# Hybrid attention and RWKV-7 block: the recurrent state kept relative to the middle of its next chunk

## The chip, the cores and the metric

The kernel runs on the 8 cores of one Trainium2 chip. The time is the device time in microseconds of the slowest core, from one launch. Each core computes the output of its own tile of 128 tokens; for the recurrence it walks through all tiles up to its own (zeros stand ahead of the first ones, so that every core does the same amount of work).

## What is computed

```python
h = rms_norm(x, attn_norm_g);  z = h @ w_in
A = sliding_window_attention(q, k, v, sinks)          # window 128, 8 heads
def step(S, inp):                                     # RWKV-7, per head a 64x64 state S
    rt, wt, kt, vt, at, bt = inp                      # at = -kk, bt = kk * a
    sa = S @ at
    S = S * wt + outer(sa, bt) + outer(vt, kt)        # wt: decay of each key channel
    return S, S @ rt
x = x + concat([A, group_norm_and_gate(y)]) @ w_out
x = x + relu(rms_norm(x) @ w_up)**2 @ w_down
out = rms_norm(x, final_norm_g)
```

SEQ = 1024, D_MODEL = 1024, 8 RWKV heads of 64, D_FF = 4096, everything in float32.

## The kernel before, in words

The program has three stages. In the first (to about 158 us) the cores load x, normalise it and compute the projections `unit(n)`; every matmul with weights is made of three float32r passes. The second stage (to about 405 us) is the recurrence over `TILES` = 8 tiles of 128 tokens, each cut into two chunks of 64; the attention of the own tile is laid between the work of the last tile. The third stage is the output projection and the MLP in 72 pieces.

The recurrence of a tile t is chunked. The log decay is summed along a chunk (`cs`, a scan of VectorE) and is then taken relative to the chunk's middle, position 31: `dm = cs - cs[31]`. From it come `e2 = exp(+dm)` on the keys' side, `e1 = exp(-dm)` on the queries' side (for the own tile alone), `pm = exp(-cs[31])`, the decay from the chunk's start to its middle, `pe = exp(-dm[63])`, from its middle to its end, and `pc = pm * pe`, over the whole chunk, 8 numbers in each of 128 partitions (4 pairs of heads by 2 chunks). `at`, `bt`, `kt`, `rt` are the scaled vectors relative to the middle. The state is kept at the chunk boundary, so step `hats` makes second copies that are relative to it: `ah = at * pm` for the reading of the state, `bh = bt * pe` (stored in `dm`) and `kh = kt * pe` (stored in `e2`) for its update, and `rq = rt * pm` for the output of the own tile.

The steps by their names and lines (`TT_` is a helper, so VectorE's tensor_tensor instructions all carry L1057 and GpSimd's L839; ScalarE's activations all carry L493, TensorE's plain products L1445, its transposes L1368):

- `lab`, `lak`: products of `bt` and of `kt` with `at` within a chunk; `li`, `y1` to `y5`, `z1` to `z5`: the inverse of a triangular 64x64 matrix by doubling, with VectorE masking (`IY`), ScalarE copying (`X`) and VectorE transposing (`XT`, at the end `TT`); `y5` is copied to `IYL` (L1170), which `z5` reads.
- `tr_b`, `tr_k`: TensorE's transposes of `dm` (= bh) and `e2` (= kh); ScalarE copies them to `B_tok`, `K_tok`. `tr_v` the same for v.
- `lakv`, `as0`, `u0`, `kv0`, `bu0` and, for the second chunk, `as1`, `u1`, `kv1`, `bu1`: the walk over the state. GpSimd first makes `S_dec = state * pc` (L913 on), TensorE adds the update in a PSUM bank, and VectorE makes the next `state = bank + S_dec` in one instruction of 128x256 (`new_state`, L1186).
- For the following tile: `lora`, `ssq`, `cum` (with the instructions `xw` L1084 and the scan `cs` L1087 on VectorE), `mid` (`dm`), `exps` (ScalarE's `pm`, `pe`, `e2`; GpSimd's `xw` and then `pc`), `dpe` (GpSimd's `aa<-aa,kk`), `abk` (GpSimd's `bt`; VectorE's `kt` and `at` L1116), `hats`; GpSimd's `kk<-zT,vecs` belongs to step `tanh` of the tile after that.

All engines follow one table that was written by hand: `FIRST` (tile 0, mixed with the last projections), `ITERATION` seven times, `ITERATION_LAST` and `TAIL`. In `ITERATION` an entry's number is its distance to the loop's tile: `("bu1", -1)` works on the tile before, `("exps", 1)` on the tile after. Each engine executes its own part of every step in the order of this table, and waits on semaphores (`need(name, n)`: the n-th instruction of that name has ended). So in one iteration of the loop three tiles are in work, and the steps stand in this order:

```python
... ("rnT", 1), ("mid", 1), ("y3", 0), ("as1", -1), ("kv1", -1), ("rx", 1), ("z3", 0), ("exps", 1),
("u1", -1), ("y4", 0), ("dpe", 1), ("bu1", -1), ("abk", 1), ("z4", 0), ("y5", 0), ("hats", 1), ("tr_v", 1),
("z5", 0), ("tr_b", 1), ("gs", 1), ("tanh", 2),   # then lab, lak, tr_k of the next iteration
```

Of the kernel before, what the change touches and what calls it, by code (L numbers as in the profile page):

```python
# [83 lines left out]
    ("dpe", 1), ("bu1", -1), ("abk", 1), ("z4", 0), ("y5", 0), ("hats", 1), ("tr_v", 1), ("z5", 0), ("tr_b", 1),  # L84
# [15 lines left out]
OWN_STEPS = ("gs", "bonus")  # L100
# [74 lines left out]
def build(nc, x, x_own_in, w_units, w_rest, vec, sinks, far, w2a2, g2, ln_w, ln_b, g_final, out):  # L175
    with ExitStack() as ctx:
# [68 lines left out]
        at, rt, bt, kt = (r(n, block) for n in ("at", "rt", "bt", "kt"))  # L245
# [487 lines left out]
        def _(pool):  # L733
# [169 lines left out]
            def hats(t):  # L903
                need("bt", t + 1)
                need("pe", t + 1)
                TT_(per_chunk(dm[:]), per_chunk(bt[:]), spread(pe_[t % 2][:], CHUNK)).then_inc(done["bh"], 1)
                if t == OWN:
                    need("rt", 1)
                    need("k2", TILES)
                    TT_(e1[:], zo[:, 0:PAIRS, :], k2[:]).then_inc(done["rk"], 1)  # L910
                    TT_(per_chunk(rq[:]), per_chunk(rt[:]), spread(pm[t % 2][:], CHUNK)).then_inc(done["rq"], 1)

            def decayed(c):  # L913
                def state_decayed(t):
# [3 lines left out]
                    need("pc", t + 1)  # L918
# [40 lines left out]
        def _(dve):  # L959
# [225 lines left out]
            def bu(c):  # L1185
                def new_state(t):  # L1186
# [648 lines left out]
```

## Time and profile before

| | us |
|---|---|
| median of 2 runs | 539.81 (537.12 and 542.51) |
| the profiled execution | 537.96 |
| its span on the slowest core, core 3 | 536.2 |
| spans of the other cores | 528.6 to 535.5 |
| busy in core 3's span: TensorE, VectorE, GpSimd, ScalarE | 481.7, 378.1, 250.6, 225.9 |

The profiled execution has 1.76 us around its span. Starts are counted from the span's first instruction. "Busy" is the time in which an engine executes an instruction, its waits for a shared resource within an instruction included. The chain of waits goes back from the last instruction to whatever released each one; in a row of the timeline, what stands in brackets is the idle time ahead of the instruction and what ended it.

### The profile page before, as it was taken

Reading aid. Unit: us, or ns where it says so; the run is one execution under the profiler, and the core shown is the slowest. Engines: PE = TensorE matmul, PEld = TensorE weight load, DVE = VectorE, ACT = ScalarE, POOL = GpSimd, SP = SyncE. Lnnn points to the kernel's source line nnn. Section 1 sums busy time; section 2 is a strip of 40 time slices with the busy share of each in tenths; the row PEclk is TensorE's granted clock in tenths of the full one; section 3 lists DMA queues with packets and bytes.
Section 4 is the critical chain, followed back from the end, with each engine's and each line's share of the span. In section 5 each row is a group of like instructions: output and inputs, shape, how many; then the busy total and the mean of one; then the engine's idle time right before and its main releaser. Section 6 shows DMA issues by size and latency. Waiting matters only on the chain.

```text
span 536.2 us, 14444 instructions; the slowest of 8 cores (528.6 to 536.2 us)
## 1 busy us (share of the span) xinstructions
PE 481.7 (90%) x6096; PEld 414.1 (77%) x6096; DVE 378.1 (70%) x530; ACT 225.9 (42%) x401; POOL 250.6 (47%) x222
## 2 busy tenths in 40 slices
PE   3899999999969898989898989899997799799884
PEld 3678888888968797979797979789876577577753
DVE  3836256438896987777888777756337789988993
ACT  3750010003432444444444434416414587586762
POOL 5868834114592545353545353802013355555552
PEclk9999999999989997979898979769998799999998
DMA  8991221112521000000000000100132699999951
GB/s 229 290 281 64 80 78 40 54 65 78 160 77 42 3 4 2 4 3 2 4 2 4 3 2 4 42 2 4 41 119 80 196 239 329 342 320 297 345 205 39
DMA packets 16047, 56.01 MB, mean 104 GB/s; under 512 B 2160, under 2 KB 2160, under 8 KB 15984
## 3 DMA queue, kind: packets, MB, share of 16 engines
q1 hardware_dynamic: 15984, 55.09, 32.4%
q8 instruction: 49, 0.80, 0.6%
q14 instruction: 14, 0.11, 0.1%
HBM read 54.56 MB, written 0.52 MB: 103 GB/s over the span
## 4 chain that ended last, share of the span: by engine, by line
PE 63%; DVE 19%; issue 7%; ACT 4%; POOL 4%; DMA 1%; POOLq 0%; SPq 0%; DVEq 0%; ACTq 0%
PE bank L1445 18%; PE bank L1396 17%; DVE w_lo L1057 8%; PE bank L1368 4%; PE bank L1401 4%; PE bank L1707 4%; PE bank L1710 3%; PE bank L1704 3%; PE bank L1651 2%; PE bank L1616 2%; ACT w_hi L493 2%; PE bank L1664 2%; PE bank L1641 1%; DVE XT L1182 1%; DMA w_raw<-in_x 1%
## 5 line engine op out<-in xcount | busy, mean ns | idle before, releaser
L1057 DVE TENSOR_TENSOR w_lo<-w_raw,w_hi 128x1024 fp32r<-128x1024 f32 x48 | 88.9, 1892 | 13.3 <-ACT w_hi L493 13.3
L839 POOL TENSOR_TENSOR w_lo<-w_raw,w_hi 128x1024 fp32r<-128x1024 f32 x24 | 63.3, 2636 | 66.5 <-ACT w_hi L493 66.5
L493 ACT ACTIVATE w_hi<-w_raw 128x1024 fp32r<-128x1024 f32 x72 | 75.2, 1059 | 25.5 <-PE bank L1710 24.6
L763 POOL TENSOR_TENSOR wu_lo<-w_raw,wu_hi 128x512 fp32r<-128x512 f32 (+1 forms) x20 | 44.8, 2244 | 54.6 <-ACT wu_hi L493 54.4
L493 ACT ACTIVATE wu_hi<-w_raw 128x1024 fp32r<-128x1024 f32 x20 | 21.0, 1056 | 90.7 <-PE bank L1396 68.7
L1445 PE MATMUL bank<-X,LT 64*64 64x64 f32 (+1 forms) x1280 | 48.2, 223 | 0.6 <-DVE zkv L1019 0.5
L1396 PE MATMUL bank<-h_hi,wu_hi 128*128 128x512 f32 x144 | 47.5, 393 | 0.5 <-DVE h_lo L976 0.5
L1396 PE MATMUL bank<-h_hi,wu_lo 128*128 128x512 f32 x144 | 47.0, 389 | 0.0
L1396 PE MATMUL bank<-h_lo,wu_hi 128*128 128x512 f32 x144 | 47.0, 389 | 0.0
L493 ACT ACTIVATE X<-bank 128x256 f32<-128x256 f32 x64 | 24.5, 384 | 52.1 <-PE bank L1445 49.7
L1445 PEld LDWEIGHTS bank<-X,LT 64*64 64x64 f32 x1280 | 42.9, 136 | 4.2 <-issue 1.1
L1445 PE MATMUL bank<-IY,XT 64*64 64x64 f32 x1024 | 39.0, 222 | 2.5 <-DVE IY L1057 2.4
L1015 DVE TENSOR_TENSOR z_tmp<-bank,rs1b 128x512 f32<-128x512 f32 x18 | 11.7, 688 | 40.4 <-PE bank L1396 40.4
L1445 PEld LDWEIGHTS bank<-IY,XT 64*64 64x64 f32 x1024 | 34.6, 136 | 4.7 <-DVE IY L1057 4.6
L1396 PEld LDWEIGHTS bank<-h_hi,wu_hi 128*128 128x128 f32 x144 | 27.0, 188 | 6.6 <-issue 1.1
L1396 PEld LDWEIGHTS bank<-h_lo,wu_hi 128*128 128x128 f32 x144 | 27.0, 188 | 5.8 <-issue 0.2
L1396 PEld LDWEIGHTS bank<-h_hi,wu_lo 128*128 128x128 f32 x144 | 27.0, 188 | 5.7
L1057 DVE TENSOR_TENSOR IY<-bank,level 128x256 f32<-128x256 f32 x64 | 24.9, 413 | 4.9 <-PE bank L1445 4.3
L1401 PE MATMUL bank<-h_hi,wu_hi 128*128 128x256 f32 x88 | 25.4, 289 | 1.1 <-DVE z_tmp L1019 1.1
L1182 DVE STREAM_TRANSPOSE XT<-X 128x256 f32<-128x256 f32 x48 | 19.1, 424 | 9.9 <-ACT X L493 9.6
L839 POOL TENSOR_TENSOR rn<-rn,neg_half 128x8 f32<-128x8 f32 x8 | 13.4, 1676 | 27.1 <-DVE rn L1080 27.1
L1707 PE MATMUL bank<-w_lo,u_hi 128*128 128x512 f32 x64 | 20.4, 400 | 5.3 <-DVE w_lo L1057 5.3
(237 smaller groups left out, 1164.4 us busy)
## 6 DMA issues: line engine op xcount, KB each, us to landing
w_raw<-in_w_rest SPq DMA_DIRECT2D x72, 512.0 KB, 7.3
w_raw<-in_w_units SPq DMA_DIRECT2D x20, 512.0 KB, 5.1
w_raw<-in_x SPq DMA_DIRECT2D x8, 512.0 KB, 10.6
x<-in_x_own SPq DMA_DIRECT2D x1, 512.0 KB, 3.5
gf_s<-in_g_final SPq DMA_DIRECT2D x1, 512.0 KB, 9.2
out<-y_out SPq DMA_DIRECT2D x2, 256.0 KB, 2.5
w2a_s<-in_w2a SPq DMA_DIRECT2D x1, 256.0 KB, 13.0
g_s<-in_g SPq DMA_DIRECT2D x1, 256.0 KB, 14.8
```

What stands on the lines that cost most here:

```text
L493: return nc.scalar.activation(o, i, f, **kw)
L763: G.tensor_tensor(flat(wu_lo[n % UNIT_RING][:])[:, c], w_raw[n % RAW][:, c], flat(wu_hi[n % UNIT_RING][:])[:, c].bitcast(F32), ALU.subtrac ...
L839: return G.tensor_tensor(o, a, b, op)
L1057: return V.tensor_tensor(o, a, b, op)
L1182: V.transpose(flat(to[:]), flat(X[g][:])).then_inc(done["XT"], 1)
L1368: return nc.tensor.transpose(to, src, ident[:])
L1396: o = M(ps[2 * (n % 2) + h][:], w[u_][:, k, :], a[:, 2 * h:2 * h + 2, k, :], start=first, stop=last)
L1401: o = M(ps[4 + n % 2][:, 0:2 * P], w[u_][:, k, :], a[:, TILES // 2 - 1, k, :], start=first, stop=last)
L1445: return M(to, w, m, start=True, stop=True)
L1704: M(ps[banks + h][:], hi[:, k, :], wh[:, h * HALF:(h + 1) * HALF], start=first, stop=False)
L1707: M(ps[banks + h][:], hi[:, k, :], wl[:, h * HALF:(h + 1) * HALF], start=False, stop=False)
L1710: o = M(ps[banks + h][:], lo[:, k, :], wh[:, h * HALF:(h + 1) * HALF], start=False, stop=last)
```

## The change

1. The state is now kept relative to the middle of the chunk that will read it. TensorE's `as0`, `as1` read `at` itself (which gets two buffers, as `ah` had), and `yy` reads `rt`. `ah` and `rq` are gone.
2. `tr_b` and `tr_k` transpose `bt` and `kt` themselves; `bh` and `kh` are gone, and with them the step `hats`. What is left of it is `own_rk` of the own tile (`e1 = r * k`, GpSimd).
3. The factor from one middle to the next belongs to two chunks, for the second chunk of a tile to two tiles. `pc` is now made by two GpSimd instructions of 128x4 in `exps(t)`: chunk 0 of tile t as pe[0] * pm[1] of tile t, and chunk 1 of tile t-1 as pe[1] of tile t-1 by pm[0] of tile t, in the other buffer. Ahead of them GpSimd waits for `state` 2(t-1), the second state of tile t-2, where it waited for `Sd` 2(t-1).
4. The update from the middle of a chunk has to be scaled as well: `new_state` is four scalar_tensor_tensor instructions of 128x64, one for each pair of heads, each `bank * pc + S_dec` with a column of `pc` as its scalar, where it was one addition.
5. The waits for buffers follow: GpSimd's `bt` also waits for `tr_b` of the tile before, VectorE's `kt` for `tr_k`, ScalarE's `e2` for `bt` and `kt` of the tile before, in place of waits in `mid` and `exps`.

```diff
@@ ScalarE, exps(t)
-                need("ah", t - 1)
-                need("pc", t - 1)
+                need("pc", 2 * (t - 2) + 1)
                 A(pm[b][:], per_chunk(cs[:])[:, :, CHUNK // 2 - 1], ACT.Exp, scale=-LOG_DECAY).then_inc(done["pm"], 1)
...
-                if t:
-                    wait_full(act, "tr_k", t - 1)
+                need("bt", t)
+                need("kt", t)
                 A(e2[:], dm[:], ACT.Exp, scale=LOG_DECAY).then_inc(done["e2"], 1)
@@ GpSimd, exps(t)
                 need("pm", t + 1)
                 need("pe", t + 1)
-                need("Sd", 2 * (t - 1))
-                TT_(pc[t % 2][:], pm[t % 2][:], pe_[t % 2][:]).then_inc(done["pc"], 1)
+                b = t % 2
+                need("state", 2 * (t - 1))
+                TT_(pc[b][:, 0::CHUNKS], pe_[b][:, 0::CHUNKS], pm[b][:, 1::CHUNKS]).then_inc(done["pc"], 1)
+                if t:
+                    TT_(pc[1 - b][:, 1::CHUNKS], pe_[1 - b][:, 1::CHUNKS], pm[b][:, 0::CHUNKS]).then_inc(done["pc"], 1)
@@ GpSimd, abk(t)
                     wait_full(pool, "lak1", t - 1)
+                    wait_full(pool, "tr_b", t - 1)
                 TT_(bt[:], aa[:], e2[:]).then_inc(done["bt"], 1)
@@ GpSimd, hats(t)
-                TT_(per_chunk(dm[:]), per_chunk(bt[:]), spread(pe_[t % 2][:], CHUNK)).then_inc(done["bh"], 1)
-                if t == OWN:
...
-                    TT_(per_chunk(rq[:]), per_chunk(rt[:]), spread(pm[t % 2][:], CHUNK)).then_inc(done["rq"], 1)
@@ GpSimd, decayed(c)
-                    need("pc", t + 1)
+                    need("pc", 2 * (t + c) + 1)
@@ VectorE, abk(t)
                     wait_full(dve, "lak1", t - 1)
+                    wait_full(dve, "tr_k", t - 1)
                 TT_(kt[:], k2[:], e2[:]).then_inc(done["kt"], 1)
                 need("kk", t + 1)
                 need("dpe", t + 1)
-                V.scalar_tensor_tensor(out=at[:], in0=kk[:], scalar=-1.0, in1=xw[:],
+                if t > 1:
+                    dve.wait_ge(r_full, 2 * (t - 1))
+                V.scalar_tensor_tensor(out=at[t % 2][:], in0=kk[:], scalar=-1.0, in1=xw[:],
                                        op0=ALU.mult, op1=ALU.mult).then_inc(done["at"], 1)
@@ VectorE, hats(t)
-                TT_(per_chunk(ah[b][:]), per_chunk(at[:]), spread(pm[b][:], CHUNK)).then_inc(done["ah"], 1)
...
-                TT_(per_chunk(e2[:]), per_chunk(kt[:]), spread(pe_[b][:], CHUNK)).then_inc(done["kh"], 1)
@@ VectorE, new_state(t)
-                    TT_(flat(state[1 - c][:]), ps[S_BANK][:, 0:PAIRS * HEAD], flat(S_dec[:]), ALU.add)\
-                        .then_inc(done["state"], 1)
+                    for a in range(PAIRS):
+                        i = CHUNKS * a + c
+                        o = V.scalar_tensor_tensor(out=state[1 - c][:, a, :], in0=ps[S_BANK][:, a * HEAD:(a + 1) * HEAD],
+                                                   scalar=pc[t % 2][:, i:i + 1], in1=S_dec[:, a, :],
+                                                   op0=ALU.mult, op1=ALU.add)
+                    o.then_inc(done["state"], 1)
@@ TensorE
-                need("bh", t + 1)
-                four("tr_b", t, lambda to, a: turned(to, dm[:, a, :]))
+                need("bt", t + 1)
+                four("tr_b", t, lambda to, a: turned(to, bt[:, a, :]))
```

The order of GpSimd's queue in the iteration that makes `bt` of tile 2 (of before; `state_147` is the state's buffer for the second chunk, `pc_88` and `pe_86` those of tile 2):

```order
L839 TENSOR_TENSOR S_dec<-state_147,pc_88 128x256 [waits s_state,s_pc,s_zero]
L839 TENSOR_TENSOR xw<-dm,xw 128x512 [waits s_cs,s_dm]
L839 TENSOR_TENSOR pc_88<-pm_84,pe_86 128x8 [waits s_Sd,s_pe,s_pm]
L839 TENSOR_TENSOR aa<-aa,kk 128x512 [waits s_t2,s_kk]
L839 TENSOR_TENSOR bt<-aa,e_108 128x512 [waits bank_full3,s_e2,s_kka]
L839 TENSOR_TENSOR dm<-bt,pe_86 128x512 [waits s_pe,s_bt]
L839 TENSOR_TENSOR kk<-zT,vecs 128x512 [waits s_at]
```

The same stretch of GpSimd's queue in the changed kernel (`state_145` is again the second chunk's buffer):

```order
L839 TENSOR_TENSOR S_dec<-state_145,pc_88 128x256 [waits s_state,s_pc,s_zero]
L839 TENSOR_TENSOR xw<-dm,xw 128x512 [waits s_cs,s_dm]
L839 TENSOR_TENSOR pc_88<-pe_86,pm_84 128x4 [waits s_state,s_pe,s_pm]
L839 TENSOR_TENSOR pc_89<-pe_87,pm_84 128x4
L839 TENSOR_TENSOR aa<-aa,kk 128x512 [waits s_t2,s_kk]
L839 TENSOR_TENSOR bt<-aa,e_108 128x512 [waits bank_full3,bank_full7,s_e2,s_kka]
L839 TENSOR_TENSOR kk<-zT,vecs 128x512 [waits s_at]
```

`dm<-bt,pe` is gone, there are two short `pc` instructions, and the wait for `s_state` now stands ahead of the first of them, with `aa`, `bt` and `kk` queued behind it.

VectorE's queue of before in the same iteration, from the second state on (`IYL` 128x4x32 is the copy that `z5` reads):

```order
L1057 TENSOR_TENSOR state0_146<-bank6,S_dec_148 128x256 [waits s_Sd,s_full]
L1057 TENSOR_TENSOR kt_113<-k2_109,e2_108 128x512 [waits bank_full3,s_e2,s_k2]
L1116 SCALAR_TENSOR_TENSOR at_110<-kk_104,xw_102 128x512 [waits s_dpe,s_kk]
L1182 STREAM_TRANSPOSE TT10_142<-X0_118 128x256 [waits s_X]
L1182 STREAM_TRANSPOSE TT11_143<-X1_119 128x256 [waits s_X]
L1170 COPY IYL0_74<-bank0 128x4x32 [waits bank_full0]
L1170 COPY IYL1_75<-bank1 128x4x32 [waits bank_full1]
L1057 TENSOR_TENSOR ah0_125<-at_110,pm0_84 128x512 [waits r_full,s_pm,s_at]
L1057 TENSOR_TENSOR e2_108<-kt_113,pe0_86 128x512 [waits s_bt,s_pe,s_kt]
L1057 TENSOR_TENSOR LT0_114<-bank0,strict_67 128x256 [waits bank_full0]
```

And VectorE's queue of the changed kernel there:

```order
L1183 SCALAR_TENSOR_TENSOR state0_144<-bank6,pc0_88,S_dec_146 128x64 [waits s_Sd,s_full]
L1183 SCALAR_TENSOR_TENSOR state0_144<-bank6,pc0_88,S_dec_146 128x64 x3
L1056 TENSOR_TENSOR kt_113<-k2_109,e2_108 128x512 [waits bank_full3,bank_full7,s_e2,s_k2]
L1119 SCALAR_TENSOR_TENSOR at0_110<-kk_104,xw_102 128x512 [waits r_full,s_dpe,s_kk]
L1172 STREAM_TRANSPOSE TT10_140<-X0_118 128x256 [waits s_X]
L1172 STREAM_TRANSPOSE TT11_141<-X1_119 128x256 [waits s_X]
L1160 COPY IYL0_74<-bank0 128x4x32 [waits bank_full0]
L1160 COPY IYL1_75<-bank1 128x4x32 [waits bank_full1]
L1056 TENSOR_TENSOR LT0_114<-bank0,strict_67 128x256 [waits bank_full0]
```

The addition became four instructions, and the two products ahead of `LT` are gone.

## Rows read from the trace of the kernel before

**Rows 1.** Spans and granted clock of two cores.
```profile
core 1: 528.6 us, clock 0.954
...
core 3: 536.2 us, clock 0.939
```

**Rows 2.** Chain that ended last, core 3 (start us, us, what).
```profile
223.69 0.83 DVE xw L1084
...
250.83 0.83 DVE xw L1084
```

**Rows 3.** The same chain on core 1, two neighbouring iterations.
```profile
246.94 0.83 DVE xw L1084
...
271.09 0.83 DVE xw L1084
```

**Rows 4.** Busy by windows, core 3: TensorE, loads, VectorE, ScalarE, GpSimd; clock, DMA.
```profile
264.00:266.00 2.00, 2.00 (x40) 1.60 (x42) 0.00 (x0) 0.94 (x3) 0.00 (x0) 0.50 0.00 0
```

**Rows 5.** Timeline, core 3, one iteration (start us, us, engine, instruction, [idle before]).
```profile
250.75 0.62 POOL L873 TENSOR_SCALAR aa<-aa 128x512 f32<-128x512 f32 x1 [1.82 <-ACT aa L493]
250.83 0.82 DVE L1084 TENSOR_SCALAR xw<-xw 128x512 f32<-128x512 f32 x1
...
256.74 0.38 POOL L839 TENSOR_TENSOR pc<-pm,pe 128x8 f32<-128x8 f32 x1 [0.96 <-ACT pm L493]
...
258.43 1.27 POOL L839 TENSOR_TENSOR bt<-aa,e 128x512 f32<-128x512 f32 x1
258.61 0.42 DVE L1057 TENSOR_TENSOR state<-bank,S_dec 128x256 f32<-128x256 f32 x1 [0.23 <-PE bank L1664]
258.95 1.30 DVE L1057 TENSOR_TENSOR kt<-k,e 128x512 f32<-128x512 f32 x1
...
259.78 1.37 POOL L839 TENSOR_TENSOR dm<-bt,pe 128x512 f32<-128x512 f32 x1
260.17 1.52 DVE L1116 SCALAR_TENSOR_TENSOR at<-kk,xw 128x512 f32<-128x512 f32 x1
...
261.62 0.76 DVE L1182 STREAM_TRANSPOSE TT<-X 128x256 f32<-128x256 f32 x2
...
262.31 0.44 DVE L1170 COPY IYL<-bank 128x128 f32<-128x128 f32 x2
...
262.61 1.58 PE L1445 MATMUL bank<-TT,IYL 64*64 64x32 f32 x32 [1.39 <-DVE IYL L1170]
...
264.12 1.11 PE L1368 MATMUL bank<-ident,dm 128*128 128x128 f32 x4
...
266.35 0.76 DVE L1057 TENSOR_TENSOR LT<-bank,strict 128x256 f32<-128x256 f32 x2 [2.38 <-PE bank L1445]
```

**Rows 6.** Timeline of VectorE, core 3, the loop's first iteration.
```profile
173.83 0.42 DVE L1084 TENSOR_SCALAR xw<-xw 128x512 f32<-128x512 f32 x1
...
180.90 0.67 DVE L1057 TENSOR_TENSOR kt<-k,e 128x512 f32<-128x512 f32 x1
181.50 1.76 DVE L1116 SCALAR_TENSOR_TENSOR at<-kk,xw 128x512 f32<-128x512 f32 x1
```

**Rows 7.** Two VectorE groups, core 3: durations ns min/median/max; below, busy us, mean ns.
```profile
L1102 DVE SCALAR_TENSOR_TENSOR k<-aa,vecs x8: 711/715/1667, 150.9 to 334.1; 128x512 f32<-128x512 f32 x8
...
L1170 DVE COPY IYL<-bank 128x128 f32<-128x128 f32 x16 | 3.7, 262 | 0.5 <-PE bank L1445 0.5
```

**Rows 8.** Timeline, core 3, tile 0.
```profile
151.99 0.65 POOL L839 TENSOR_TENSOR pc<-pm,pe 128x8 f32<-128x8 f32 x1
...
154.90 1.75 DVE L1116 SCALAR_TENSOR_TENSOR at<-kk,xw 128x512 f32<-128x512 f32 x1
156.18 1.37 POOL L839 TENSOR_TENSOR dm<-bt,pe 128x512 f32<-128x512 f32 x1
...
157.60 1.11 PE L1368 MATMUL bank<-ident,dm 128*128 128x128 f32 x4 [3.90 <-POOL dm L839]
```

**Rows 9.** Timeline of TensorE on core 1, `z5` of one iteration.
```profile
258.72 1.12 PE L1445 MATMUL bank<-TT,IYL 64*64 64x32 f32 x32 [1.39 <-DVE IYL L1170]
```

More of the change, by code:

```diff
@@ L83 @@
     ("rnT", 1), ("mid", 1), ("y3", 0), ("as1", -1), ("kv1", -1), ("rx", 1), ("z3", 0), ("exps", 1), ("u1", -1), ("y4", 0),
-    ("dpe", 1), ("bu1", -1), ("abk", 1), ("z4", 0), ("y5", 0), ("hats", 1), ("tr_v", 1), ("z5", 0), ("tr_b", 1),
+    ("dpe", 1), ("bu1", -1), ("abk", 1), ("z4", 0), ("y5", 0), ("own_rk", 1), ("tr_v", 1), ("z5", 0), ("tr_b", 1),
     ("gs", 1), ("tanh", 2),
@@ L99 @@
 ]
-OWN_STEPS = ("gs", "bonus")
+OWN_STEPS = ("gs", "bonus", "own_rk")
 ORDER = list(FIRST)
@@ L243, in build @@
         LATE_AT = r.at
-        at, rt, bt, kt = (r(n, block) for n in ("at", "rt", "bt", "kt"))
+        at0, rt, bt, kt = (r(n, block) for n in ("at0", "rt", "bt", "kt"))
         LT = [r(f"LT{i}", square) for i in range(2)]
@@ L252, in build @@
         m_hi = r("m_hi", [P, KT, P], F32R)
-        rq, yc = r("rq", block), r("yc", block)
-        ah = [r(f"ah{i}", block) for i in range(2)]
+        r.at += 4 * HALF
+        yc = r("yc", block)
+        at = [at0, r("at1", block)]
+        r.at += 4 * HALF
         B_tok = [r(f"B_tok{i}", toks) for i in range(2)]
@@ L901, in abk, with own_rk @@
                     TT_(rt[:], zo[:, 0:PAIRS, :], e1[:]).then_inc(done["rt"], 1)
-            def hats(t):
-                need("bt", t + 1)
-                need("pe", t + 1)
-                TT_(per_chunk(dm[:]), per_chunk(bt[:]), spread(pe_[t % 2][:], CHUNK)).then_inc(done["bh"], 1)
-                if t == OWN:
-                    need("rt", 1)
-                    need("k2", TILES)
-                    TT_(e1[:], zo[:, 0:PAIRS, :], k2[:]).then_inc(done["rk"], 1)
-                    TT_(per_chunk(rq[:]), per_chunk(rt[:]), spread(pm[t % 2][:], CHUNK)).then_inc(done["rq"], 1)
+            def own_rk(t):
+                need("rt", 1)
+                need("k2", TILES)
+                TT_(e1[:], zo[:, 0:PAIRS, :], k2[:]).then_inc(done["rk"], 1)
             def decayed(c):
@@ L1090, in mid @@
                 need("cs", t + 1)
-                if t:
-                    wait_full(dve, "tr_b", t - 1)
+                need("e2", t)
+                need("pe", t)
+                need("dp", t)
                 TT_(per_chunk(dm[:]), per_chunk(cs[:]),
@@ L1293, in _ @@
             run({"proj": proj, "mix": mix_, "lora": lora, "ssq": ssq, "cum": cum, "mid": mid, "rx": rx, "abk": abk,
-                 "hats": hats, "lab": lab, "lak": lak, "li": li, "bu0": bu(0), "bu1": bu(1),
+                 "lab": lab, "lak": lak, "li": li, "bu0": bu(0), "bu1": bu(1),
                  "sc0": scores(0), "sc1": scores(1), "sc2": scores(2), "sc3": scores(3), "m": sc_max, "den": den_, "o": o_,
@@ L1482, in tr_b @@
             def tr_b(t):
-                need("bh", t + 1)
-                four("tr_b", t, lambda to, a: turned(to, dm[:, a, :]))
+                need("bt", t + 1)
+                four("tr_b", t, lambda to, a: turned(to, bt[:, a, :]))
             def tr_k(t):
-                need("kh", t + 1)
-                four("tr_k", t, lambda to, a: turned(to, e2[:, a, :]))
+                need("kt", t + 1)
+                four("tr_k", t, lambda to, a: turned(to, kt[:, a, :]))
             def tr_v(t):
@@ L1640, in from_state @@
                     for h, a, g, c in each_head():
-                        o = M(ps[R_BANKS[g]][rows(ch), a * HEAD:(a + 1) * HEAD], halves(ah[t % 2], g)[:, a, rows(ch)], halves(state[ch], g)[:, a, :],
+                        o = M(ps[R_BANKS[g]][rows(ch), a * HEAD:(a + 1) * HEAD], halves(at[t % 2], g)[:, a, rows(ch)], halves(state[ch], g)[:, a, :],
                               start=False, stop=True, skip_group_check=True)
@@ L1681, in yy @@
                     for ch in range(CHUNKS):
-                        M(to[rows(ch)], halves(rq, g)[:, a, rows(ch)], halves(state[ch], g)[:, a, :],
+                        M(to[rows(ch)], halves(rt, g)[:, a, rows(ch)], halves(state[ch], g)[:, a, :],
                           start=True, stop=False, skip_group_check=True)
```

28 lines of the change are left out of this document (10 added, 18 removed).

## Prediction

> **What bounds the kernel now.** I read the page first: TensorE is busy for nine tenths of the span of 536.2 us, but that is a mean over three stages, and busy time cannot say what a shorter chain would give. The second view is the list of cores: core 1 ends at 528.6 us with a mean granted clock of 0.954, core 3 at 536.2 with 0.939 [rows 1]. The diff touches the recurrence alone, so the third view is the chain that ended last: in the loop it repeats with one iteration, and from one `xw` of VectorE to the next are 250.83 - 223.69 = 27.14 us on core 3 [rows 2], but 271.09 - 246.94 = 24.15 us on core 1 [rows 3]. The work is the same, so an iteration has some 3 us that hang on TensorE's granted clock: on core 3 there is a stretch at 0.50, the 1.2 GHz level, around 265 us [rows 4]. TensorE's one longer pause stands ahead of it.
>
> The fourth view, the timeline, shows that pause [rows 5]. The reader is to look at four things.
> - `z5` on TensorE starts at 262.61 after 1.39 us of idling for `IYL` of VectorE.
> - VectorE is late there since it is held up: `kt` takes 1.30 us and `at` 1.52 us. Free, `kt` takes 0.67 [rows 6], and a scalar_tensor_tensor of this size 0.71 [rows 7]. Both lie beside GpSimd's `bt` (258.43 to 259.70) and `dm<-bt,pe`, that is bh (259.78 to 261.15). The times fit taking turns better than sharing: `at` ends 0.54 us after bh. In the loop's first iteration it takes 1.76, right behind a free `kt` [rows 6].
> - Behind `z5` comes `tr_b` at 264.12, long after bh has ended at 261.15. So `tr_b` does not wait for bh; it waits for `z5` ahead of it in the queue.
> - VectorE's two products of `hats` lie between `IYL`, which ends at 262.75, and 266.35 - 2.38 = 263.97, where VectorE begins to idle until TensorE has made `lab`. Their 1.2 us are hidden.
>
> **The change part by part.** All sums are for core 3 of the profiled execution, which took 537.96 us: 536.2 of span and 1.76 around it. The two timed runs took 537.12 and 542.51, with a median of 539.81; the profiled one lies 1.85 below that median and near the lower run. About 2% is what a measurement of this kernel can tell from no change.
>
> *ah and kh on VectorE.* Seven times 1.2 us of work, value 0: TensorE's `lab` covers them, with 2.38 us to spare. Without that cover they would cost 1.2 each. `rq` of the own tile is as far from any wait, value 0.
>
> *bh on GpSimd, tile 0.* Here TensorE sits idle for 3.90 us until bh ends; bh starts at 156.18 and `tr_b` at 157.60 [rows 8]. Now `tr_b` waits for `bt`, which was done when bh started: 157.60 - 156.2 = 1.4 us sooner. `lab` behind it needs `at`, which ends at 154.90 + 1.75 = 156.65, within the 1.1 us of `tr_b`. Term: -1.4.
>
> *bh in the loop, and the new wait.* The order of GpSimd's queue decides. Before, `pc` started at 256.74, `bt` ended at 259.70, bh at 261.15. Now `pc` waits for `state` 2(t-1). With t = i+1 in iteration i this is the second state of tile i-1, the one that VectorE makes in this very iteration, at 258.61. Queued behind it are the second `pc`, `aa<-aa,kk`, `bt` and the next tile's `kk`; for `bt` wait `tr_b` and `lab`. So the 1.37 us of bh go, and `bt` comes later all the same. With E the end of the new state:
> - Price of the state. The instruction of 256 columns took 0.42 and `kt` of 512 took 0.67, about 1 ns per column; two copies of 128 took 0.44 together (`IYL`), 0.22 each. For 64 columns that is 0.22 - 0.065 = 0.155 from start to start, and the last counts in full, 0.22: 3 x 0.155 + 0.22 = 0.69. Bounds: 0.42 (no dearer than the one instruction) and 4 x 0.262 = 1.05, by the mean of the 128-column copy over all its clocks [rows 7]. I take 0.69, since that pair is the nearest row. It is +0.27, so E = 259.03 + 0.27 = 259.30.
> - `kt` is next on VectorE and starts 0.08 before E, as it did: 259.22 to 259.89, free this time. The first `pc` is released at E, so it comes second and ends about 259.95. In tile 0 a `pc` took 0.65 [rows 8], here 0.38 [rows 5]: it too can wait its turn.
> - `at` is queued at 259.82 and gets the next turn: 0.06 of waiting and 0.71, end 260.6. Before it ended at 261.69.
> - The second `pc` ends at 260.65. `aa`, a product of the same size as `bt`, takes 1.27 like it, to 261.9; `bt`, 0.08 later, ends at 263.25. The `TT` transposes run beside GpSimd's work without loss, as they do now.
> - `TT` starts at 260.5, `IYL` 0.69 later, `z5` 0.30 after that (262.61 - 262.31): 261.5 in place of 262.61. It lasts 1.12 at the full clock [rows 9], 1.58 here, so it ends at 262.6 or 263.1.
> - `tr_b` then waits for `bt`: 263.25 + 0.05 = 263.30. Before: 264.12 here, and 262.61 + 1.12 = 263.73 at the full clock. The gain is 0.82 or 0.43. For iterations 1 to 5 I take 0.55, below the middle, since `bt` ends last in every case. Term: 5 x -0.55 = -2.75.
>
> In the loop's first iteration no state is made. The second `pc` (+0.35) pushes `aa` and `bt`, and with them `at`, which waits out `bt` in [rows 6]: +0.35. In the seventh, the own tile's, GpSimd has `rt` besides, and `z5` runs at the low clock; by the same steps `tr_b` comes an estimated 0.7 sooner. Terms: +0.35 and -0.7.
>
> *The first state of each iteration.* `xw` stands behind it at 250.83 and takes 0.82 beside GpSimd's `aa` (250.75 to 251.37) [rows 5]. Free it took 0.42 [rows 6], so 0.40 of it is waiting, and a state that ends 0.27 later only uses that up. Term 0; beyond 0.40 it would cost in full.
>
> *The tail.* I let the own tile's first state, for which the rest of its recurrence waits, cost in full: +0.27 (bounds 0 and 0.63).
>
> *Waits that moved.* `e2` on ScalarE waits for `bt` and `kt` of the tile before, a whole iteration old; `bt` and `kt` wait for `tr_b` and `tr_k` of the tile before, as old; the `pc` of a second chunk is made one iteration ahead of its use. Term 0. A wait that was fresh would show as ScalarE's idle time ahead of `e2`.
>
> Sum: -1.4 - 2.75 + 0.35 - 0.7 + 0 + 0.27 = -4.2 us. 537.96 - 4.2 = 533.8.
>
> **A rule on small instructions.** The row for two copies gives 0.155 us from start to start for 64 columns. The Trainium skill, "VectorE: DVE Perf Modes", section on the TRN2 errata, says that every instruction pays a fixed latency, so that many small tiles pay it each time, and gives (N+151)/0.96 ns for a float32 tensor_tensor: an estimate of 0.22 for one part and 0.90 for four. By that page each state costs 0.2 us more than I have it, in six iterations and the tail, and the time would be an estimated 535.4. It speaks against the change and stands beside rival 2.
>
> **The rivals.**
> 1. *GpSimd keeps its turn (slower than before).* Place: VectorE's `at`. If both `pc` pass ahead of it and `aa` has begun when `at` is queued, `at` waits out `aa` (1.27) and ends near E + 2.95 = 262.25, not 261.69. Then `z5` and `tr_b` come 0.55 later than before in six iterations: -1.4 + 0.35 + 6 x 0.55 + 0.27 = +2.5, so 540.5 us. It decides from the point at which `aa` starts before `at` is queued. For it: `at` loses 1.05 us in this way in [rows 6]. Against: `pc` is released only at E, and `kt` and `at` stand back to back.
> 2. *Small instructions are dear.* At 1.05 for four the state ends 0.63 later: `bt` and `tr_b` 0.36 later than I have them in six iterations, `xw` beyond its slack by 0.23 in six, the tail by 0.36: -4.2 + 2.2 + 1.4 + 0.4 = -0.2, so 537.8 us.
> 3. *The clock comes back.* TensorE's pause of 1.39 us splits into about 0.3 ahead of `z5` and 0.7 behind it. If the stretches at 0.50 go, the slowest core walks like core 1: 528.6 + 1.76 - 4.2 = 526.2 us. For it: 24.15 against 27.14 us per iteration. Against: core 1 has the same pause of 1.39 [rows 9] and keeps its clock, so the pause alone does not decide.
> 4. *It doesn't do what it says in the loop.* `bt` takes the place of `z5` as the gate, with no gain: only tile 0, the first iteration and the tail count, 537.96 - 1.4 + 0.35 + 0.27 = 537.2 us.
>
> **How the numbers follow.** My forecast 0.48, rival 1 0.12, rival 2 0.12, rival 3 0.14, rival 4 0.14. The likeliest case alone would lie in 531.5 to 535.5 (0.43 to 0.82 per iteration, 0.42 to 0.9 for the state). The range for 8 in 10 reaches to rival 3 on one side and just short of rival 1 on the other: 526.5 to 540.0. Faster by over 2% (below 527.2) needs rival 3: 0.12. Slower by over 2% needs rivals 1 and 2 together and a lower clock: 0.03. Within 2%: 0.85.
>
> **What would show each step right or wrong.** `tr_b` of tile 0 starting right behind `bt`, TensorE's pause there 1.4 shorter; in the loop four state parts in about 0.69; GpSimd's first `pc` waiting for VectorE's state, over 2 us later than before; `kt` near 0.67 and `at` below 0.9; `z5` some 2.2 us behind the state's end where it was 3.6, and `tr_b` waiting for `bt`; iterations near 26.4 us where they took 27.14. The prediction is wrong if `at` stays at 1.5 or more, if the parts take over 0.9, if TensorE's pause moves whole to `tr_b`, or if the stretches at the low clock change in number.

## The result and the profile after

| | before | changed |
|---|---|---|
| median, us | 539.64 (10 runs, 537.12 to 542.51) | 522.43 (11 runs, 520.77 to 573.42) |
| the profiled execution | 537.96 | 521.59 |
| its slowest core | core 3, 536.2 | core 5, 519.9 |

The ratio is 0.966 with a 95% interval of 0.963 to 0.970: faster by 3.4%. In some executions the cores of one die show a lower clock and the time is longer; the ratios leave these out, as they do four of the changed kernel's eleven (537.34 to 573.42), and go by the others (here 520.77 to 524.19). The forecast was 533.8 us with a range of 526.5 to 540.0, so the time lies below the range. What came true is nearest to rival 3, the clock that comes back (526.2 us), which had a chance of 0.14; the range began just above it.

The cores of the changed kernel, beside [rows 1]:

```profile
core 1: 516.3 us, clock 0.980
...
core 3: 517.2 us, clock 0.978
...
core 5: 519.9 us, clock 0.974
```

The spans lie close together now, 515.5 to 519.9, and the clock has risen on every core. The next two fences are windows of the second stage (us, busy time of TensorE, weight loads, VectorE, ScalarE, GpSimd, then the granted clock, DMA share and GB/s). First core 3 of the kernel before:

```profile
165.00:345.00 180.00, 167.40 (x3945) 153.37 (x3947) 142.58 (x281) 75.29 (x191) 84.69 (x83) 0.91 0.02 6
```

Then the changed kernel, core 5:

```profile
165.00:345.00 180.00, 167.57 (x4187) 152.75 (x4184) 135.09 (x327) 78.08 (x197) 78.45 (x86) 0.99 0.02 6
```

TensorE is busy for the same 167 us of the 180 in both, but it finishes 4187 matmuls where it finished 3945. The granted clock is either 1.00 or 0.50 (1.2 GHz), so a mean of 0.91 means (1 - 0.91) / 0.5 x 180 = 32 us at 1.2 GHz, and 0.99 means 4 us. Before, the eight cores had 0.91 to 0.95 in this window; now they have 0.99 or 1.00. The chain of waits on core 5 shows what that makes of an iteration, against 27.14 us in [rows 2] and 24.15 in [rows 3]:

```profile
222.70 0.34 DVE xw L1083
...
246.59 0.34 DVE xw L1083
...
270.47 0.34 DVE xw L1083
```

23.88 us on all cores, in 37 of 40 iterations (five from the second `xw` on, on eight cores); the other three take 25.4. Before, 32 of these 40 were longer than 24.2 us, 17 by 1.5 and 15 by 3.0 us. So there are two effects: every iteration is shorter by 24.15 - 23.88 = 0.27 us even at the full clock, and hardly any iteration is stretched any more. The timeline of one iteration, core 5, beside [rows 5]:

```profile
253.88 0.86 DVE L1183 SCALAR_TENSOR_TENSOR state<-bank,pc,S_dec 128x64 f32<-128x64 f32 x4 [0.24 <-PE bank L1658]
254.66 0.68 DVE L1056 TENSOR_TENSOR kt<-k,e 128x512 f32<-128x512 f32 x1
254.91 1.09 POOL L839 TENSOR_TENSOR pc<-pe,pm 128x4 f32<-128x4 f32 x2 [3.86 <-DVE state L1183]
255.26 0.69 DVE L1119 SCALAR_TENSOR_TENSOR at<-kk,xw 128x512 f32<-128x512 f32 x1
...
256.55 0.45 DVE L1160 COPY IYL<-bank 128x128 f32<-128x128 f32 x2
256.85 1.12 PE L1439 MATMUL bank<-TT,IYL 64*64 64x32 f32 x32 [0.36 <-DVE IYL L1160]
257.31 1.26 POOL L839 TENSOR_TENSOR bt<-aa,e 128x512 f32<-128x512 f32 x1
...
258.62 0.66 PE L1362 MATMUL bank<-ident,bt 128*128 128x128 f32 x4 [0.65 <-POOL bt L839]
```

- `kt` takes 0.68 (it took 1.30) and `at` 0.69 (1.52). GpSimd stands still for 3.86 us until the new state is made, so nothing large runs beside them.
- TensorE's pause ahead of `z5` is 0.36 where it was 1.39, and ahead of `tr_b` there is a new one of 0.65. `tr_b` waits for `bt`, which ends at 257.31 + 1.26 = 258.57, as forecast. So TensorE still idles for 1.01 us around `z5`, but in two pieces. That is the point of what follows.

Tile 0 on core 5, beside [rows 8]:

```profile
155.88 1.59 POOL L839 TENSOR_TENSOR bt<-aa,e 128x512 f32<-128x512 f32 x1
...
157.53 0.66 PE L1362 MATMUL bank<-ident,bt 128*128 128x128 f32 x4 [2.45 <-POOL bt L839]
```

`tr_b` follows `bt`, and the pause of 3.90 is 2.45, shorter by 1.45.

### The profile page after: what moved, and what is told of

The parts are those of the page before. It is cut to its first block, busy times and chain, and to the rows that moved or that the text cites. A ratio compares the mean times of both kernels' runs of the same rounds, so it can differ in the third digit from the quotient of the medians.

```text
span 519.9 us, 14461 instructions; the slowest of 8 cores (515.5 to 519.9 us)
## 1 busy us (share of the span) xinstructions
PE 468.6 (90%) x6096; PEld 402.2 (77%) x6096; DVE 359.2 (69%) x559; ACT 226.7 (44%) x401; POOL 240.3 (46%) x220
## 4 chain that ended last, share of the span: by engine, by line
PE 58%; DVE 19%; POOL 7%; issue 6%; ACT 3%; POOLq 0%; DVEq 0%; ACTq 0%
PE bank L1390 16%; PE bank L1439 15%; DVE w_lo L1056 8%; PE bank L1395 4%; PE bank L1701 4%; PE bank L1704 3%; PE bank L1698 3%; PE bank L1362 3%; PE bank L1645 3%; POOL bt L839 2%; POOL aa L839 2%; DVE state L1183 2%; ACT w_hi L495 2%; PE bank L1658 1%; PE bank L1611 1%
## 5 line engine op out<-in xcount | busy, mean ns | idle before, releaser
L1056 DVE TENSOR_TENSOR IY<-bank,level 128x256 f32<-128x256 f32 x64 | 24.7, 412 | 4.5 <-PE bank L1439 4.1
L1395 PE MATMUL bank<-h_lo,wu_hi 128*128 128x256 f32 x88 | 25.1, 285 | 0.0
```

The costliest lines, as they stand in the source:

```text
L1056: return V.tensor_tensor(o, a, b, op)
L1395: o = M(ps[4 + n % 2][:, 0:2 * P], w[u_][:, k, :], a[:, TILES // 2 - 1, k, :], start=first, stop=last)
```

## The experiments

No kernel leaves work out. Some add work whose result nobody reads, as their expectations say. In the fences, rows of windows and timelines have the columns told above. All times stand beside runs of the kernel before on the same chip. The chips differ, so a variant is set against the changed kernel, or against another variant, by their ratios; the changed kernel's is 0.966.

### Is it the pause or the wait? (on the kernel before)

**e1_fill.** TensorE's pause ahead of `z5` is filled; VectorE and GpSimd stay as they were.

```diff
+                    if k == LEVELS - 1 and t < OWN:
+                        need("state", 2 * t)
+                        for _ in range(8):
+                            turned(ps[S_BANK][:, 2 * P:3 * P], ident[:])
```

> Theory A (the changed kernel is faster since TensorE's pause ahead of z5 shrank and its clock no longer falls): in the kernel before, 8 extra transposes of a constant fill most of the pause of 1.39 us ahead of z5. The stretches at 1.2 GHz in the loop go, an iteration takes 24.15 us on every core (it was 24.15 to 27.14), and the time falls to about 528 us although TensorE does more work. Theory B (shorter work on VectorE and GpSimd made it faster, the clock only went along): nothing is shorter here, the time stays at 539 us or grows.

Measured: 534.59 us, the median of 5 runs (525.22 to 540.24), beside 541.95; the ratio, 0.974 (0.950 to 0.999), rests on two of them, 531.33 and 525.22. The 528 us expected is the mean of these two, not the median. In the best run all eight cores lay between 519.6 and 523.4. In the profiled one cores 1, 2, 4 and 5 had a clock of 0.74 to 0.77 between 345 and 405 us, with the end of the loop and the attention, and ended at 529.6 to 532.8 us; the other four had 0.91 to 0.93 there and ended at 518.5 to 522.6. Timeline, core 0:

```profile
231.29 1.04 PE L1368 MATMUL bank<-ident 128*128 128x128 f32 x8
...
232.85 1.12 PE L1445 MATMUL bank<-TT,IYL 64*64 64x32 f32 x32 [0.53 <-DVE IYL L1170]
```

Its windows:

```profile
165.00:345.00 180.00, 171.17 (x4241) 157.17 (x4237) 151.25 (x303) 77.83 (x197) 87.00 (x87) 1.00 0.02 6
```

The granted clock is 1.00 (0.98 to 1.00 on the eight cores) with the old, late `at` and the old bh, and the iteration lasts 24.16 us on all eight cores. Eight superfluous transposes make the kernel before up to 17 us faster. For the loop the pause decides; how much time this brings, the two runs bound only loosely.

**e2_wait.** Only the new wait of GpSimd: `need("Sd", 2 * (t - 1))` ahead of `pc` becomes `need("state", 2 * (t - 1))`.

> The kernel before with the new wait alone: GpSimd's pc waits for the second state of this iteration. Freed kt and at (0.68 and 0.70 us in place of 1.30 and 1.52), z5 1.1 us sooner, but bh, still there, ends some 0.7 us after z5 and holds tr_b. Theory A: TensorE's pauses add up to about 2.0 us per iteration, more than before, so the low clock stays; an iteration takes 24.8 us at the full clock and the time is 538 to 544 us. Theory C (what counts is that kt and at are freed, so that no single pause ahead of z5 is left): low stretches go and the time is near 530 us.

Measured: 543.0 us, ratio 1.004 (1.000 to 1.007). Timeline, core 1:

```profile
282.22 0.68 DVE L1057 TENSOR_TENSOR kt<-k,e 128x512 f32<-128x512 f32 x1
282.48 0.49 POOL L839 TENSOR_TENSOR pc<-pm,pe 128x8 f32<-128x8 f32 x1 [3.41 <-DVE state L1057]
282.82 0.69 DVE L1116 SCALAR_TENSOR_TENSOR at<-kk,xw 128x512 f32<-128x512 f32 x1
...
287.50 0.66 PE L1368 MATMUL bank<-ident,dm 128*128 128x128 f32 x4 [1.95 <-POOL dm L839]
```

The wait alone frees `kt` and `at`, but with bh still in the queue TensorE's pause only moves, to 1.95 us ahead of `tr_b`. An iteration is longer even at the full clock (24.7), and 30 of the 40 are stretched beyond that. So it isn't a matter of `z5`: the low clock also comes with a pause ahead of `tr_b`.

**e5_parts.** Only the state in four parts, with a constant one as the scalar.

> The kernel before with the state made by four scalar_tensor_tensor instructions of 128x64 (the scalar is a column of ones, so the numbers are the same). The four take 0.86 us in place of 0.42. Theory A with the turns of VectorE and GpSimd: nothing comes later, since xw stands 0.40 us in GpSimd's aa and kt stands in GpSimd's bt until 259.65 whenever it is queued; an iteration takes 24.2 us at the full clock, time within 1 us of the kernel before. The prediction's rival 2 (small instructions are dear): 0.4 us in each iteration for each state, 543 us or more.

Measured: 540.22 us, ratio 0.997 (0.995 to 1.000). Timeline, core 6:

```profile
230.63 0.86 DVE L1192 SCALAR_TENSOR_TENSOR state<-bank,ones,S_dec 128x64 f32<-128x64 f32 x4 [0.23 <-PE bank L1667]
231.41 0.87 DVE L1057 TENSOR_TENSOR kt<-k,e 128x512 f32<-128x512 f32 x1
...
247.45 0.41 DVE L1084 TENSOR_SCALAR xw<-xw 128x512 f32<-128x512 f32 x1
```

The parts take 0.86 in place of 0.42, yet `xw`, which took 0.82 [rows 5], now takes 0.41, and `kt` 0.87 in place of 1.30: their waiting is used up. An iteration is 0.05 us longer (24.20).

### Take parts of the change back (on the changed kernel)

**e4_late_at.** Two VectorE transposes of a constant, ahead of `at` from tile 2 on, bring the late `at` and the pause back.

```diff
+                if t > 1:
+                    need("dmy", 2 * (t - 2))
+                    for i, n in enumerate((HALF, HALF // 2)):
+                        V.transpose(scratch[i][:, 0:n], keep[:, 0:n]).then_inc(done["dmy"], 1)
```

> The changed kernel with two idle transposes on VectorE (about 1.1 us) between kt and at, so that TensorE's pause ahead of z5 is 1.4 to 1.5 us again, as in the kernel before; z5 ends 0.4 to 0.5 us after bt. At the full clock an iteration takes 24.3 us, which is +3 us in all. Theory A: the low stretches come back as in the kernel before and the time is 533 to 540 us. Theory B: only the 3 us are seen, 525 to 526 us.

Measured: 538.83 us, ratio 0.997 (0.987 to 1.008). Timeline and window, core 0:

```profile
254.82 1.03 DVE L1120 STREAM_TRANSPOSE scratch<-keep 128x512 f32<-128x512 f32 x2
...
257.80 1.92 PE L1443 MATMUL bank<-TT,IYL 64*64 64x32 f32 x32 [1.75 <-DVE IYL L1164]
```

```profile
260.00:264.00 4.00, 4.00 (x78) 3.22 (x78) 1.99 (x6) 1.01 (x4) 1.21 (x2) 0.50 0.02 4
```

The whole gain is gone. At the full clock an iteration is 24.55, 0.67 more than in the changed kernel; that is some 4 us over six iterations. The other 12 of 16 are left for the clock, 0.91 to 0.94 on the eight cores between 165 and 345 us; 37 of the 40 iterations are stretched.

**e8_late_fill.** e4 again, with the eight transposes of e1 in TensorE's pause (for 0 < t < OWN).

> As the run with the late at (538.8 us): two idle transposes on VectorE ahead of at, but with 8 transposes of a constant on TensorE in the pause ahead of z5. VectorE is as late as there. Theory A: TensorE's pause is 0.5 to 0.7 us, the low stretches in the loop go, an iteration takes 24.5 us and the time is 525 to 527 us. Theory B (the late at itself costs the time): 538 us or more.

Measured: 526.17 us, ratio 0.973 (0.962 to 0.983). Timeline, core 0:

```profile
231.11 1.12 PE L1443 MATMUL bank<-TT,IYL 64*64 64x32 f32 x32 [0.88 <-DVE IYL L1164]
```

VectorE is as late as in e4, and an iteration is again 24.55 us, but now in all 40: the clock is 0.99 or 1.00. Between e4 and e8 there is nothing but the fill. They ran on two chips, with the kernel before at 541.95 and at 540.79; their ratios lie 0.025 apart, 13 us, and the intervals do not touch. So a late `at` is cheap, and a long pause is dear. This is the cleanest pair of the study.

**e3_relaxed.** The new wait loosened: `need("state", 2 * (t - 1))` becomes `need("state", 2 * (t - 2) + 1)`.

> The changed kernel with pc waiting for the state that it has to wait for (the first of tile t-2) and not for the later one, so GpSimd makes pc, aa and bt about 2.5 us sooner and meets kt again. If the turns work as read: kt waits out bt (1.2 to 1.3 us), at is free (0.7), z5 starts 0.6 us later than in the changed kernel, tr_b no longer waits for bt and starts about 0.1 us sooner. Theory A: TensorE's pauses sum to 0.95 us in place of 1.0, no low stretches, time 521 to 523 us. Theory C (one longer pause ahead of z5 is what makes the clock fall, two short ones don't): some low stretches come back, 525 to 535 us.

Measured: 525.75 us, ratio 0.972 (0.959 to 0.985). Timeline, core 1:

```profile
250.75 1.27 POOL L839 TENSOR_TENSOR bt<-aa,e 128x512 f32<-128x512 f32 x1
251.55 1.01 DVE L1056 TENSOR_TENSOR kt<-k,e 128x512 f32<-128x512 f32 x1
252.49 0.68 DVE L1119 SCALAR_TENSOR_TENSOR at<-kk,xw 128x512 f32<-128x512 f32 x1
...
254.08 1.12 PE L1439 MATMUL bank<-TT,IYL 64*64 64x32 f32 x32 [0.69 <-DVE IYL L1160]
...
255.13 0.66 PE L1362 MATMUL bank<-ident,bt 128*128 128x128 f32 x4
```

Now `bt` is early and `kt` waits for it a little, while `at` is free and `tr_b` has no wait. An iteration is 23.50 in 38 of 40, shorter than the changed kernel's 23.88. So the wait is a cost of 0.38 us, and it is the missing bh that frees `at`. The kernel is no faster for it. In the profiled execution stray stretches at 1.2 GHz lie around the last iteration: seven cores end between 517.9 and 521.5 us and core 0 at 530.1. The time falls into the range expected if the low stretches came back, but in the loop hardly any did; why the other runs (524.60 to 525.77) stay above the changed kernel is not shown.

**e6_hats_back.** Two products of the size of ah and kh on VectorE behind `IYL`, into scratch.

```diff
+                TT_(per_chunk(view(scratch[0][:], PAIRS)), per_chunk(at[t % 2][:]), spread(pm[t % 2][:], CHUNK)).then_inc(done["dmy"], 1)
...
+                TT_(per_chunk(view(scratch[1][:], PAIRS)), per_chunk(kt[:]), spread(pe_[t % 2][:], CHUNK)).then_inc(done["dmy"], 1)
```

> The changed kernel with two products of the size and operands of ah and kh again on VectorE behind IYL, into tiles that nobody reads (tiles 1 to 7). The prediction put their worth at 0, since TensorE's lab covers them: then 522 us. Rival (turns): both operands lie in SBUF, they stand beside GpSimd's aa and bt, which now run late, and push bt; tr_b starts 0.4 to 0.7 us later, TensorE's pause grows to about 1.5 us, an iteration takes 24.4 us at the full clock, and with low stretches the time is 526 to 537 us.

Measured: 525.51 us, ratio 0.971 (0.969 to 0.974), so 3 us over the changed kernel. Timeline, core 1:

```profile
282.08 1.12 PE L1450 MATMUL bank<-TT,IYL 64*64 64x32 f32 x32 [0.36 <-DVE IYL L1171]
282.16 0.85 DVE L1056 TENSOR_TENSOR scratch<-at,pm 128x512 f32<-128x512 f32 x1
282.54 1.59 POOL L839 TENSOR_TENSOR bt<-aa,e 128x512 f32<-128x512 f32 x1
282.93 1.75 DVE L1056 TENSOR_TENSOR scratch<-kt,pe 128x512 f32<-128x512 f32 x1
...
284.18 0.66 PE L1373 MATMUL bank<-ident,bt 128*128 128x128 f32 x4 [0.98 <-POOL bt L839]
```

`bt` lies beside these products now, which it did not before. It takes 1.59 where it took 1.26, and `tr_b` waits 0.98 where it waited 0.65: 0.33 us in each iteration (24.21). It is the first product, the one like ah, that `bt` waits out; the second waits out `bt` itself and takes 1.75. (kh of before also waited for `bt` by a semaphore, which the second product does not, so kh is not put back exactly.)

e6 also answers a question that the other runs leave open: is it the longest pause that counts, or the sum of TensorE's idling? Windows of one iteration at the full clock, core 1, first here, then in the kernel before (the iteration of [rows 3]):

```profile
297.44:321.64 24.20, 22.59 (x592) 20.84 (x589) 20.77 (x48) 11.15 (x29) 11.80 (x13) 1.00 0.01 3
```

```profile
246.94:271.09 24.15, 22.53 (x595) 20.84 (x593) 20.53 (x42) 11.15 (x28) 11.86 (x13) 1.00 0.01 3
```

TensorE idles for 24.20 - 22.59 = 1.61 us here and for 24.15 - 22.53 = 1.62 in the kernel before. What differs is the longest piece, 0.36 and 0.98 in place of 1.39. With them 12 of the 40 iterations are stretched, each by about 1.5 us, where before it was 32, 15 of them by 3.0. So with about the same work and idling on TensorE, splitting the pause helps, though not wholly.

**e12_tile0.** In tile 0 alone, the product bh on GpSimd behind `bt`, with `tr_b` waiting for it.

> The changed kernel with one product of bh's size again on GpSimd behind bt of tile 0, for which tr_b of tile 0 waits (its result is not read). The prediction's term for tile 0: TensorE's pause there grows from 2.45 back to 3.90 us and the recurrence starts 1.4 us later; 523.8 us if nothing else changes. If the pause lets the clock fall to 1.2 GHz at the loop's start, up to 1.5 us more.

Measured: 523.5 us, ratio 0.968 (0.966 to 0.971), 1.1 us over the changed kernel. Timeline, core 5:

```profile
157.88 1.08 PE L1367 MATMUL bank<-ident,bt 128*128 128x128 f32 x4 [3.94 <-POOL dm L839]
```

The old pause of 3.9 us is back in the trace. The time shows about 1.1 of the 1.4 us, by ratios that lie only 0.002 apart, less than their intervals; so the trace shows this term, and the time does not contradict it.

### A shorter iteration still

**e7_pc_late.** On the changed kernel, both `pc` and their wait move behind `bt` in GpSimd's queue, as a step of their own.

```diff
-    ("dpe", 1), ("bu1", -1), ("abk", 1), ("z4", 0), ("y5", 0), ("own_rk", 1), ("tr_v", 1), ("z5", 0), ("tr_b", 1),
+    ("dpe", 1), ("bu1", -1), ("abk", 1), ("pcs", 1), ("z4", 0), ("y5", 0), ("own_rk", 1), ("tr_v", 1), ("z5", 0), ("tr_b", 1),
```

> The changed kernel with the two pc instructions behind bt in GpSimd's queue, so aa and bt wait for no state. Theory A: bt ends before kt is queued, kt and at are both free, z5 starts as early as in the changed kernel, with 0.36 us of waiting, and tr_b follows it without waiting for bt (0.65 us less pause). An iteration takes 23.2 to 23.3 us, no low stretches in the loop, and the time is 518 to 519 us. If pauses did not matter for the clock the gain would be the same; if bt is not the gate, no gain: 522 us.

Measured: 522.99 us, ratio 0.966 (0.962 to 0.971), the same as the changed kernel, although an iteration lasts only 23.19 us. Timeline of core 1, then windows of core 5:

```profile
271.17 1.27 POOL L839 TENSOR_TENSOR bt<-aa,e 128x512 f32<-128x512 f32 x1
272.29 0.69 DVE L1058 TENSOR_TENSOR kt<-k,e 128x512 f32<-128x512 f32 x1
272.91 0.68 DVE L1121 SCALAR_TENSOR_TENSOR at<-kk,xw 128x512 f32<-128x512 f32 x1
274.50 1.12 PE L1441 MATMUL bank<-TT,IYL 64*64 64x32 f32 x32 [0.37 <-DVE IYL L1162]
275.55 0.66 PE L1364 MATMUL bank<-ident,bt 128*128 128x128 f32 x4
```

```profile
320.00:330.00 10.00, 8.62 (x174) 7.29 (x167) 5.37 (x14) 2.89 (x8) 5.69 (x8) 0.69 0.16 57
330.00:334.00 4.00, 3.52 (x32) 2.68 (x34) 1.38 (x4) 0.43 (x1) 0.83 (x2) 0.50 0.00 0
334.00:338.00 4.00, 4.00 (x46) 3.12 (x42) 1.59 (x5) 0.65 (x2) 0.00 (x0) 0.50 0.00 0
```

In the own tile's iteration, where GpSimd makes `rt` besides, TensorE idles several times, and on four of the eight cores the clock then stays low for some 17 us. Those cores end at 516.0 to 521.5 us, the others at 512.8 to 515.5. The time is that of the slowest core, so the shorter iterations don't show.

**e9_best, e10_changed_again, e11_best_again.** e9 is e7 with six transposes ahead of `z5` of the tile before the own one (`t == OWN - 1`); e10 is the changed kernel again, on e9's chip; e11 is e9 again, on another one.

> The kernel with pc behind bt, with 6 transposes of a constant on TensorE ahead of z5 in the one iteration that makes the own tile's vectors. There at waits for GpSimd's rt, z5 had idled for 1.10 us and the clock then stood at 1.2 GHz for 17.1 us on four cores. Theory A: that stretch goes on most cores, the slowest core ends near 516 us and the time is 517 to 519 us (522.99 without the transposes). If the stretch has another cause (ScalarE's K_tok or the queries' products behind it), the time stays at 522 to 523 us.

> The changed kernel itself, on the same chip and beside the same runs of the kernel before, so that the version above can be set against it: 522.4 us in its first timing, ratio 0.9663; 521 to 523 us and a ratio of 0.964 to 0.970 here.

> The same kernel as the best one (pc behind bt, 6 transposes ahead of z5 of the own tile's iteration), measured once more, since the kernel before stood at 549 us in its first timing. Theory A: 517 to 519 us beside a kernel before of 540 us, ratio 0.958 to 0.962, against 0.9663 for the changed kernel.

Measured: e9 526.39 and e10 529.83 us, on a chip on which the kernel before took 549.21; e9 is 3.4 us below e10, but cores 6 and 7 of that chip had a clock of only 0.90 to 0.92 in every run of both, so that tells little. e11 took 523.65 us, ratio 0.967 (0.964 to 0.970), so it is no faster than the changed kernel. The cores of e11:

```profile
core 3: 511.2 us, clock 0.981
core 4: 511.4 us, clock 0.981
core 5: 521.9 us, clock 0.958
```

Windows of core 5 and of core 4 at the start of the attention's work:

```profile
350.00:370.00 20.00, 19.31 (x238) 17.43 (x238) 6.38 (x15) 8.24 (x17) 1.15 (x2) 0.73 0.15 47
```

```profile
350.00:370.00 20.00, 18.80 (x220) 15.67 (x215) 8.82 (x14) 7.77 (x15) 2.35 (x1) 1.00 0.33 106
```

Six cores end at 511.2 to 513.1, below the best core of the changed kernel (515.5). Cores 0 and 5 have one stretch at 1.2 GHz there and end at 519.1 and 521.9. None of the versions beats the changed kernel. What starts that stretch on two cores of eight was not found; nothing in the loop differs between them.

## Why the prediction missed the size

**The step that failed** is the weighing of rival 3: "core 1 has the same pause of 1.39 and keeps its clock, so the pause alone does not decide". Core 1 did not keep its clock. It had 24.15 us in the iteration of [rows 3], but the one from 197.12 and the one from 295.25 us took 25.66 each. Its mean clock was 0.954 [rows 1], against 0.980 now, and between 165 and 345 us it was 0.95 against 1.00:

```profile
165.00:345.00 180.00, 166.64 (x4056) 152.44 (x4053) 147.60 (x294) 75.91 (x192) 86.81 (x87) 0.95 0.02 6
```

One good iteration stood for the core. e1 and e8 show in both directions that the pause does decide. The forecast then took the clock as given, in "for iterations 1 to 5 I take 0.55", a value between the two levels, and did not ask whether the lower level would still occur. The prediction did name a change in the number of low stretches as a sign of being wrong, and rival 3 had the split of the pause right (about 0.3 and 0.7; measured 0.36 and 0.65). What it lacked was the weight.

How large is this part? e1's undisturbed cores, which have the full clock and none of the change, end at 518.5 to 522.6 us; the changed kernel's end at 515.5 to 519.9. So the instructions themselves brought about 3 us (the traces give 1.45 in tile 0 and 5 x 0.27 in the loop), and of the 16.4 between the two profiled executions 13 to 14 are the clock. The windows between 165 and 345 us have 32 - 4 = 28 us fewer at 1.2 GHz on the slowest cores. On core 3 of before the iteration from 223.69 us has a mean clock of 0.87, so 7.1 us at the low level, and is 3.0 us longer than one at 1.00 (27.14 against 24.15), 0.42 us for each; for 28 us that is 12, and the rest lies behind 345 us, where core 3 had a clock of 0.84 up to 405 us and core 5 now has 0.91. The Trainium skill, "TensorE: Matmul & The Clock Gate", section on HAM oscillation, charges a microsecond at the low clock with half a microsecond: an estimate of 14. The trace's 0.42 lies a little below that. The experiments give the same size: 10.6 and 16.7 us in the two runs of e1, 12 left over in e4, 13 from e4 to e8. Rival 3 itself came out too high since it took core 1 of before for a core at the full clock: with 0.95 between 165 and 345 us that core had (1 - 0.95) / 0.5 x 180 = 18 us at the low level.

**The terms of the sum**, forecast -4.2 us, shown about -3:

- *Tile 0*, -1.4: right. 1.45 in the trace; in the time it is too small to tell (e12).
- *bh in the loop*, 0.43 per iteration at the full clock: 0.27 measured. The steps happened in the order forecast: `pc` released by the state, `at` 0.69 with a free turn, `z5` at 256.85, 2.1 us behind the state's end at 254.74 (2.2 forecast), `tr_b` behind `bt`. The missing 0.16 is made up of several: the state, 0.17; before, `tr_b` at the full clock started 5.05 us behind the state's start (core 1) and not 5.12; 0.04 were lost elsewhere in the iteration (e5 shows 0.05); and `bt` ended 3.83 us behind the state's end, 0.12 sooner than forecast.
- *The state's price*, 0.69 for four parts: mis-sized. It is 0.86. Here the Trainium skill, "VectorE: DVE Perf Modes", section on the TRN2 errata, was nearer with its estimate of 0.90 than the pair of copies I went by. (With that 0.90 of the Trainium skill the sum's own steps give 533.8 + 7 x 0.2 = 535.2, an estimate, not 535.4.) The term was too small by 0.17, the largest part of what the loop's term missed.
- *xw's slack* and the moved waits, 0: right, by e5 (`xw` 0.41).
- *ah and kh*, 0: wrong as the worth of their removal in the kernel as it is now, though the sum does not move, since it reckoned `bt` without them. Their cover was VectorE's wait for `lab`, and that was there. But a product like ah would now lie beside `bt`, the instruction that TensorE waits for, and e6 shows 0.33 us per iteration, 3 us in all, with some return of the low clock among them. A term was judged by its own engine's slack, and not by whom it would hold up.
- *The first iteration and the seventh*, +0.35 and -0.7, were not measured apart.

**The other rivals.** GpSimd keeps its turn: no, `at` took 0.69. Small instructions dear at 1.05: no, 0.86. No gain in the loop: no, though the new wait does give back 0.38 us of each iteration (e3), and with the two `pc` behind `bt` 0.69 (e7).

That GpSimd and VectorE take turns held throughout: `kt` 1.30 and `at` 1.52 beside GpSimd's products, 0.68 and 0.69 without; a product of that size took 1.75 in e6. The Trainium skill, "SBUF — State Buffer", section on its two separate sides, says the same, an exclusive lock held for the whole instruction.

## What to carry to other kernels

When TensorE is busy for 90% and its mean granted clock is below that of a good stretch, first ask which pause recurs and whether it can be split or filled; here that was worth some four times what the saved instructions brought. Two checks are cheap: the clock over the whole stage on every core, not over one iteration of one core, and one run in which dummy transposes fill the pause. And with eight cores the slowest one counts, so after such a repair the next gain can hide behind one stray slow stretch on one core.

## What the runs showed of the hardware that was not expected

- A pause of TensorE of 1.39 us in an iteration of 24 brought stretches at 1.2 GHz on every core, in 32 of 40 iterations; 1.01 us of idling as 0.36 and 0.65, with 1.12 us of `z5` between them, brought them in 3. With 1.75 (e4) they came in 37, with 1.95 (e2) in 30, with 0.88 (e8) in none. With 1.34 us as 0.36 and 0.98 (e6) they came in 12, so neither the longest pause nor the sum alone tells the whole; a limit was not measured.
- More work on TensorE shortened the time: from 541.95 to as little as 525.22 us with eight more transposes per iteration (e1), and by 13 us from e4 to e8.
- The cores are not in step. At the same instructions some have a long low stretch in the last iteration and some have none (e7, e11), and that costs a core 6 to 10 us.
- In the third stage the low clock cost next to nothing in the one trace that shows it alone. Window of core 3 of e7 there:

```profile
396.00:512.00 116.00, 109.00 (x429) 89.91 (x428) 87.10 (x66) 77.37 (x85) 57.51 (x24) 0.81 0.79 259
```

  The clock is 0.81 there and 0.97 or 0.98 on cores 0 and 1, yet this core ends at 515.5 us, beside 515.1 and 512.8. A core's mean clock over the span is therefore a poor measure of its time; it must be read by stage.
